# The turn from dots to sums moved ahead of head 4, with two more places for sums between output blocks

### Which function is being tuned?

```python
def peer_ffn(h, w_query, keys1, keys2, u, v):
    ...                       # expert_id, gates: 8 heads x 16 picks for each token
    def chunk(args):
        xi, ids, g = args
        act = jnp.einsum('cd,chkd->chk', xi, u[ids])            # "dots"
        a = jax.nn.gelu(act, approximate=False) * g
        return jnp.einsum('chk,chkd->cd', a, v[ids])            # "sums"
...
for l in range(DEPTH):
    h = rms_norm(x, attn_norm_g[l])
    x = x + hybrid_mixer(h, ...)     # 6 forgetting, 4 latent, 6 stick-breaking heads, then @ w_out
    h = rms_norm(x, ffn_norm_g[l])
    x = x + peer_ffn(h, ...)
```

### What does the change do?

A new place, `turn`, stands between `head3` and `head5`. Gelu, gates, transpose and spreading are all done there, ahead of head 4 on ScalarE and VectorE, and on TensorE ahead of the scores of head 6. ScalarE loads gelu's table before it waits for the last dot. The sums start at `turn` itself, and two more places, `wo0` and `wo1`, follow the first two output blocks, so that the 32 groups are dealt over 27 places. The list of fills of the PSUM ring `pb` has the transposed coefficients after head 3 instead.

```diff
-PLACE_NAMES = (["cc", "sq", "sk", "sv", "cum", "kvup"] + [f"head{i}" for i in HEAD_POINTS] + ["y", "z", "wo", "ffn"]
+PLACE_NAMES = (["cc", "sq", "sk", "sv", "cum", "kvup"] + ["head1", "head3", "turn"] + [f"head{i}" for i in HEAD_POINTS[2:]]
+               + ["y", "z", "wo0", "wo1", "wo", "ffn"]
                + ["g0" + x for x in "abcdef"] + ["g1" + x for x in "abcd"] + ["last"])
...
-PHASES = {m: ((m + 1, "cc") if m else (0, "g1b"), (m + 1, "head3"), (m + 1, "head3"), (m + 1, "head7"), (m + 1, "last"))
+PHASES = {m: ((m + 1, "cc") if m else (0, "g1b"), (m + 1, "head3"), (m + 1, "turn"), (m + 1, "turn"), (m + 1, "last"))
           for m in range(STEPS - 1)}
...
-    WEIGH_AT[PLACES[PLACES.index(w_)]] = m_
-    GATE_AT[PLACES[PLACES.index(w_) + 1]] = m_
-    TURN_AT[PLACES[PLACES.index(w_) + 1]] = m_
+    TURN_AT[w_] = m_
...
             for i in range(HEADS):            # pb_fills
             out.append((n, f"p{i}", "a"))
-            if i < FH + MH:
-                at(f"head{i}")
+            if i == 3:
+                at("turn")
...
             def attention(n):                 # TensorE
                 for i in range(HEADS + 2):
+                    if i == 5:
+                        rows(n, "turn")
                     if i + 1 < HEADS:
                         scores(n, i + 1)
...
                 for j in range(3):            # TensorE, output
                     rows_of(n, 7 + j, f"wo{j}")
-                rows(n, "wo")
+                    rows(n, f"wo{j}" if j < 2 else "wo")
...
             def attention(n):                 # ScalarE
                 for i in range(HEADS + 1):
+                    if i == 4:
+                        turned(n, i - 1)
+                        places(n, "head3")
+                        places(n, "turn")
                     if i < HEADS:
                         first(n, i)
-                    if i >= 1:
+                    if i >= 1 and i != 4:
                         second(n, i - 1)
...
             def weigh(m):                     # ScalarE
+                nc.scalar.preload_act_table(ACT.Gelu)
                 act.wait_ge(s_dot, (m + 1) * PICKS + PICKS)
-                nc.scalar.preload_act_table(ACT.Gelu)
                 nc.scalar.activation(gel[:], dots[:], ACT.Gelu).then_inc(s_gel, 1)
...
             def places(n, label):             # ScalarE
                 at = order.next(n, label)
-                if at in WEIGH_AT:
-                    weigh(WEIGH_AT[at])
                 if at in TURN_AT:
+                    weigh(TURN_AT[at])
                     take_coef(TURN_AT[at])
...
             def attention(n):                 # VectorE
                 for i in range(HEADS + 1):
+                    if i == 4:
+                        rows(n, "turn")
                     if i < HEADS:
                         first(n, i)
...
             def rows(n, label):               # VectorE
                 at = places.next(n, label)
-                if at in GATE_AT:
-                    weights(GATE_AT[at])
+                if at in TURN_AT:
+                    weights(TURN_AT[at])
```

More of the change, by code:

```diff
@@ L102 @@
 U_AT, V_AT = {p: [] for p in PLACES}, {p: [] for p in PLACES}
-WEIGH_AT, GATE_AT, TURN_AT, ADD_AT, SPREAD_AT = {}, {}, {}, {}, {p: [] for p in PLACES}
+TURN_AT, ADD_AT, SPREAD_AT = {}, {}, {p: [] for p in PLACES}
 for m_, (u0_, u1_, w_, v0_, v1_) in PHASES.items():
@@ L197, in at @@
             out.extend((TURN_AT[n, x], "coT", "a") for x in labels if (n, x) in TURN_AT)
-        at("cc", "sq")
         out.append((n, "ncT", "v"))
-        at("sk")
         out.append((n, "cqT", "v"))
-        at("sv", "cum")
         out += [(n, x, "a") for x in ("qTm", "kTm")]
-        at("kvup")
         for i in range(HEADS):
             out.append((n, f"p{i}", "a"))
-            if i < FH + MH:
-                at(f"head{i}")
-        at("y")
+            if i == 3:
+                at("turn")
         out += [(n, x, "v") for x in ("yT0", "yT1")]
-        at("z", "wo")
         out += [(n, x, "a") for x in ("gT0", "gT1")]
-        at("ffn", *["g0" + x for x in "abcdef"])
         out += [(n + 1, x, "v") for x in ("hT0", "hT1") if n + 1 < STEPS]
-        at(*["g1" + x for x in "abcd"], "last")
     return out + [(m, "coT", "a") for m in TAIL]
@@ L888, in output @@
                     link(squares_in(n + 1))
-                places(n, "wo")
+                for x in ("wo0", "wo1", "wo"):
+                    places(n, x)
                 act.wait_ge(pa_free["v"], PA.done(n, "wo2"))
```

### What did one profiled run look like?

The page is one execution under the profiler, slowest core; times in us unless marked ns, Lnnn a source line. Parts: engine busy times, 40 slices in busy tenths (PEclk is TensorE's granted clock), DMA queues, the critical chain, the costliest instruction groups (busy, mean ns, idle before and its releaser), DMA issues.

```text
span 3280.6 us, 30492 instructions
## 1 busy us (share of the span) xinstructions
PE 1811.4 (55%) x10528; PEld 1063.5 (32%) x10528; DVE 2009.0 (61%) x4869; ACT 344.3 (10%) x883; POOL 1951.7 (59%) x2064
## 2 busy tenths in 40 slices
PE   7734578426773388721586337843678427760044
PEld 5623235303442145421263213521335204430011
DVE  1398725886177952689236882478726796189800
ACT  1200110002100031000210011000210003100000
POOL 1046665666656765567745666556665666667765
PEclk9766589756897578865798558976589756875578
DMA  6389999999999999999999999999999999999998
GB/s 225 116 336 388 409 397 414 412 410 388 393 413 412 409 383 387 412 412 410 409 389 413 411 410 402 388 413 411 385 392 414 412 410 366 395 410 410 410 410 348
DMA packets 318071, 1273.83 MB, mean 388 GB/s; under 512 B 35808, under 2 KB 37600, under 8 KB 301536
## 3 DMA queue, kind: packets, MB, share of 16 engines
q0 software_dynamic: 294912, 1073.87, 82.4%
q1 hardware_dynamic: 23008, 198.03, 14.9%
HBM read 1269.66 MB, written 2.10 MB: 388 GB/s over the span
## 4 chain that ended last, share of the span: by engine, by line
DMA 34%; PE 24%; POOL 19%; DVE 14%; issue 8%; ACT 1%; POOLq 0%; DVEq 0%; ACTq 0%
DMA ring<-in_u_dram,ids 18%; DMA ring<-in_v_dram,ids_T 12%; POOL ring L474 9%; DVE ring L1288 9%; POOL ring L488 9%; PE pa L523 8%; PE acc L720 7%; DMA w_ring<-in_w_blocks_dram 4%; PE pa L534 4%; PE pb L510 2%; PE pa L605 1%; PE yp L626 1%; ACT scr L775 1%; PE pa L552 0%; DVE scr L1190 0%
## 5 line engine op out<-in xcount | busy, mean ns | idle before, releaser
L488 POOL DMA_INDIRECT ring<-in_v_dram,ids_T x1024 | 975.7, 953 | 649.9 <-PE acc L720 354.6
L474 POOL DMA_INDIRECT ring<-in_u_dram,ids x1024 | 965.1, 943 | 656.0 <-issue 279.4
L1288 DVE CUSTOM_DVE_ANT_0 ring<-ring,acc 128x1024 f32<-128x1024 f32 x1024 | 1211.8, 1218 | 78.3 <-DMA ring<-in_u_dram,ids 55.8
L720 PE MATMUL acc<-ring,spread 128*32 128x512 f32 x4096 | 602.5, 721 | 294.2 <-DMA ring<-in_v_dram,ids_T 294.1
L523 PE MATMUL pa<-hT,w_ring 128*128 128x128 f32 x3584 | 442.8, 287 | 32.6 <-DVE scr L1048 13.2
L523 PEld LDWEIGHTS pa<-hT,w_ring 128*128 128x128 f32 x3584 | 429.6, 201 | 71.4 <-issue 44.3
L720 PEld LDWEIGHTS acc<-ring,spread 128*32 128x32 f32 x4096 | 134.8, 123 | 641.7 <-issue 634.3
L534 PE MATMUL pa<-w_ring,hT 128*128 128x384 f32 (+1 forms) x768 | 265.2, 506 | 36.1 <-DMA w_ring<-in_w_blocks_dram 35.3
L510 PE MATMUL pb<-consts,scr 128*128 128x128 f32 (+1 forms) x600 | 139.0, 367 | 217.6 <-DVEq L1097 128.7
L601 PE MATMUL pa<-kT_fox,qT 64*128 64x128 f32 (+3 forms) x96 | 67.6, 805 | 289.6 <-DVE nmax L1113 282.9
L510 PEld LDWEIGHTS pb<-consts,scr 128*128 128x128 f32 (+1 forms) x600 | 91.8, 181 | 353.6 <-DVEq L1097 138.3
(11 more groups left out here) (142 smaller groups left out, 1598.7 us busy)
## 6 DMA issues: line engine op xcount, KB each, us to landing
w_ring<-in_w_blocks_dram SPq DMA_DIRECT2D x104, 1536.0 KB, 9.3
w_ring<-in_w_blocks_dram SPq DMA_DIRECT2D x24, 1024.0 KB, 8.5
ring<-in_u_dram,ids POOLq DMA_INDIRECT x1024, 14.7
ring<-in_v_dram,ids_T POOLq DMA_INDIRECT x1024, 12.9
x_all<-in_x_dram SPq DMA_DIRECT2D x4, 512.0 KB, 12.6
out_dram<-x_all SPq DMA_DIRECT2D x4, 512.0 KB, 7.7
w_kf<-in_w_in_kf_dram SPq DMA_DIRECT2D x8, 152.0 KB, 11.6
ffn_gain<-in_ffn_g_dram SPq DMA_DIRECT2D x2, 512.0 KB, 11.3
```

What stands on the lines that cost most here:

```text
L474: pool.indirect_dma_start(out=ring[:, u_slot(i, j), :], out_offset=None, in_=u_d, in_offset=bass.IndirectOffsetOnAxis(ap=ids[:, m % 2, i * ...
L488: pool.indirect_dma_start(out=ring[:, v_slot(i, j), :], out_offset=None, in_=v_d, in_offset=bass.IndirectOffsetOnAxis(ap=ids_T[:, m % 2, i ...
L720: mm = nc.tensor.matmul(acc[j * QUAD:(j + 1) * QUAD, c * 512:c * 512 + 512], spread[:, q % 2, j, first:first + QUAD], ring[:, v_slot(i, j) ...
L1288: nc.vector.tensor_tensor_reduce(row, row, acc[:], 1.0, 0.0, ALU.mult, ALU.add, dots[:, i * G + j:i * G + j + 1]).then_inc(s_dot, 1)
```

### How fast was the old version?

| | |
|---|---|
| time, median of 3 runs | 3272.88 us (3270.16 to 3275.04) |
| profiled execution | 3282.37 us, span 3280.6 us |
| busy | PE 55%, DVE 61%, POOL 59%, ACT 10% |
| moved | 1273.83 MB, mean 388 GB/s over the span |
| of it by the indirect transfers | 1073.87 MB, 82.4% of the time of 16 DMA engines |

### What was expected?

Transfers were taken to bound the kernel, 159 MB or 387 us a step at 411 GB/s. Of 3.0 us (turn) plus 3.2 us (output blocks), 5.8 us in each of 7 steps gave 41 us: 3232 us, range 3215 to 3254.

### What happened to the run time?

Change in run time: -0.82%.

The kernel after takes 3247.82 us (median of 4 runs, 3247.26 to 3248.39), the kernel before 3273.57 us (median of 4 runs, 3270.16 to 3275.04). The ratio is 0.9918, 95% interval 0.9906 to 0.993: 25.8 us, 0.8%, faster. The profiled execution of after took 3247.26 us (span 3244.8 us), which is one of its usual times. That of before took 3282.37 us, 8.8 us over its median, so the two traces differ by 35.1 us where the medians differ by 25.8.

What follows compares the result with a forecast made beforehand.

Steps and rivals of the forecast that it cites:

- The transfers set the pace, and only their empty stretches can be won: Between turns: DMA engines loaded at 1.03 move 410 GB/s; only time in which the queues run dry can be won.
- GpSimd stopped twice a step: At the turn GpSimd waits 11.08 us, at the output blocks 14.30 us; the queues run dry at both.
- GpSimd's stop at the turn shrinks from 11 to about 3 us: At the turn: the first sum starts some 3 us after the last dot; the gap becomes less than the queue holds.
- That the slots were full when the dots ended: At the turn: GpSimd has filled all 16 slots when the dots end, then waits 11.08 us for the first sum.
- At the output blocks a group is released every 6 to 7 us, and the long stop splits up: At the output blocks: releases every 6 to 7 us should split GpSimd's stop of 14.30 us.
- The table load of 1.28 us leaves the chain: At the turn: the 1.28 us load leaves the chain of gelu, gates, transpose and spreading before the first sum.
- Nearly all of 6.2 us a step comes back, 5.8 us in each of 7 steps: Turn and output blocks: nearly all of 3.0 + 3.2 us back, say 5.8 us in each of 7 steps, 41 us.
- Both terms: Transfer time lost per step: about 3 us around the turn, 3.2 us at the output blocks.
- Earlier rows are used, because TensorE has spare time: Later in the step: TensorE has spare time, so rows that arrive earlier are used; no size given.
- The last step's tail keeps its length: Last step: its tail, with its own turn, keeps its length.
- The rival, the chain of heads pacing the step for 3300 us: Heads 5 to 15, behind two half-clock groups of sums: up to 4 us a step added, 3300 us; slower 0.05.

### Why the prediction came out as it did

Forecast was a gain of 41 us, to 3232 us (range 3215 to 3254); measured were 25.8 us, to 3247.8 us. The direction and the mechanism were right, and the size of one term was too large.

- **The transfers set the pace, and only their empty stretches can be won: right.** Full slices of the span read 408 to 414 GB/s before and after. By the Trainium skill ("Perfetto Trace Analysis", Roofline), a single active core can pull more than its share of 358 GB/s and is bounded by its 16 DMA engines at about 435 GB/s in all. The trace agrees, with 410 GB/s where the engines show no gap.
- **The main cause: GpSimd stopped twice a step, for want of slots in the ring, in most steps long enough for the queue to run dry. Shown, and both halves count.** The DMA share had fallen to 0.60 in 5 us after the turn and to 0.87 in 20 us at the output blocks of step 2; after, both read 1.02. With the turn changed and no new places at the output blocks the kernel took 3259.8 us, with the new places and the old turn 3258.3 us, with both 3247.8 us, and before 3273.6 to 3274.6 us.
- **GpSimd's stop at the turn shrinks from 11 to about 3 us: right,** 2.55 us. It is the place of the first sum that does it: with the turn early but the first sums again four heads later the stop was 12.01 us, the share 0.39, and the time 3262.5 us. That the slots were full when the dots ended was a misreading: the last dot ended at 774.3 us, and GpSimd put its 16th transfer of `v` in at 778.73 us and stopped only then.
- **At the output blocks a group is released every 6 to 7 us, and the long stop splits up: right in effect.** The releases came 7.2, 5.8 and 11.7 us apart in step 2; the stop of 7.00 us before the last of them emptied nothing.
- **The table load of 1.28 us leaves the chain: true, and worth nothing.** Loaded late again, the kernel took 3247.8 us, since TensorE waits for the first rows of `v` anyway (1.52 us with the late load, 2.80 us with the early one). The Trainium skill ("ScalarE: Activation LUTs", What ACT_TABLE_LOAD costs) gives 1283 ns for the load and about 1380 ns more for a drain. The trace agrees with the first; the second doesn't show here, as gelu starts 1.30 us after the load does.
- **Nearly all of 6.2 us a step comes back, 5.8 us in each of 7 steps: this step failed, by its size.** Per step the median gained 3.7 us. Both terms were read off step 2 and taken for all seven, and the turn's doesn't hold in all: the time from the last dot to the first sum was 8.4 to 17.8 us before, by the width of the heads between and the clock they ran at, and the turn lost nothing in steps 1 and 4, 0.4 us in step 5, 2.0 to 3.7 us in steps 2, 3 and 6, and 7.0 us in step 7. All turns of before together lost 16 us, where 7 x 3.0 = 21 us were taken, and all output blocks 22 us, as 7 x 3.2 says. Step 2 itself lost 5.8 us when counted in stretches of 5 us, and not 6.2. The dips of before do sum to 42.2 us, but 3.5 us of that lie in early step 1 (245 to 260 us), where GpSimd waits for dots, and 0.7 us elsewhere: 38 us were there to win.
- **What stands between those 38 us and the measured 25.8 us.** In the trace of after the turns still lose 2.3 us (1.9 us of it in step 3, 1185 to 1200 us), the output blocks nothing, and the step boundaries, where no dip was before, 5.8 us; early step 1 still loses 2.8 us. That makes 10.9 us, 31.3 us less than before. The rest is a matter of what is compared: the execution of before that was profiled took 3282.4 us against a median of 3273.6 us, and from it to the profiled execution of after the gain was 35.1 us. Why that execution was longer isn't shown. Taken execution by execution, the time less the dips lies between 3233.0 and 3241.8 us in all eight kernels measured (before 3240.2 us, after 3236.4 us). So a microsecond of dip cost about a microsecond, to within a scatter of some 9 us, and the usual execution of before would by this estimate have lost 32 to 41 us in dips and not 42.2.
- **Earlier rows are used, because TensorE has spare time: right.** TensorE's idle time before the sums, put down to the transfers of `v`, grew from 294 to 336 us.
- **The last step's tail keeps its length: right.** From the first transfer of its rows of `u` to the end of the span it took 354.4 us before and 353.5 us after.
- **The rival, the chain of heads pacing the step for 3300 us, did not come.** In step 2 the last head ends at 836.4 instead of 843.0 us, and the share stays at 1.02 to 1.03 through the heads. Its condition didn't hold either: only the first group of sums ran at half clock (3.64 us), the next took 1.92 us, and the granted clock was 1.00 from 785 to 800 us.

That the lost time moved to the step boundary instead was the likeliest account of the shortfall, as the dips there were new. It holds for the trace and not for the time: with the first dots put ahead of the mixer's copies the dips there went (share 1.03 instead of 0.96), and the time was 3246.6 us with one group and 3249.3 us with four, against 3247.8 us.

### What carries over to other kernels?

Where one ring feeds two consumers in turn, look at the handover: the producer can run only one ring ahead, and what restarts it is the first release by the second consumer, not the moment when its operands are ready. Put the first release, and a release every few microseconds in long stretches without any, where the queue still holds work; shortening the chain in front of it by less than its slack gives nothing. Size such a gain by the sum of the dips in DMA share over the whole span, step by step and not one step times their number, since the work in front of the handover can differ by step. Count only the dips that the change touches, check first that the profiled execution is as long as the timed median, and expect new, shorter dips elsewhere.

### What did the runs show that was not expected?

The length of a stop doesn't tell by itself whether the queue runs dry. At the step boundary a stop of 8.87 us left a share of 0.96; some 80 us earlier in the same trace, that of the kernel after, a longer one left no gap (its timeline of POOL, then that stretch):

```profile
914.73 0.94 POOL L478 DMA_INDIRECT ring<-in_v_dram,ids_T  x1 [10.70 <-PE acc L712]
```

```profile
905.00:915.00 10.00, 8.05 (x69) 6.50 (x70) 9.01 (x59) 1.22 (x3) 0.27 (x1) 1.00 1.02 416
```

What makes the difference there isn't shown.

Two kernels with 3.3 to 3.4 us less lost in dips than after (7.5 and 7.6 against 10.9 us) were 1.3 us faster and 1.5 us slower than it: a gain of that size is lost in the scatter. And the same kernel before ran between 3270.0 and 3276.6 us when timed, but took 3282.4 us in the execution that was profiled, 8.8 us over its median or a third of the gain under study.
